# Late weight sums in twos, the late heads' softmax ahead of weight blocks, and probability copies on ScalarE

### What is the reference?

```python
for l in range(DEPTH):                                   # DEPTH = 2
    fq, fk, fv, ff, bq, bk, bv, sq, sk, sv, mq, gate = _in_proj(xp, w_in[l])   # x @ W_in
    logf = jax.nn.log_sigmoid((ff + b_f[l]).astype(jnp.float32))
    sq, sk = _rope(sq, pos_p), _rope(sk, pos_p)          # rotary for group C
    mk, mv = _mem_kv(mem_prompt, w_mem_kv[l])
    outs = (_fox_prompt(fq, fk, fv, logf),               # A: 4 heads, causal, forget gates
            _band_prompt(bq, bk, bv, BAND_PREV, rel_bias[l], None),   # B: 4 heads, chunk band
            _band_prompt(sq, sk, sv, SWA_PREV, None, sinks[l]),       # C: 4 heads on 2 k/v heads
            _cross(mq, mk, mv))                          # D: 4 heads into 256 memory tokens
    xp = _merge(xp, outs, gate, w_out[l], ln_g[l], ln_b[l])
...
def _merge(x, outs, gate, w_out, g, b):
    o = jnp.concatenate([a.reshape(bsz, t, -1) for a in outs], -1) * jax.nn.silu(gate)
    return _layer_norm(ALPHA * x + jnp.einsum('btd,de->bte', o, w_out), g, b)
```

### Which lines change?

It does four things. Where VectorE made `s1`, its low part, `s4`, and its low part, it now makes both sums first and then both low parts; in `first_head` the block `a12` and both sums move there from the function behind it. In the rotary heads `soft_in`, `invert_sums`, `exps` and `scale_probs` stand ahead of some weight blocks which they stood behind. The probability copies `take_probs` of the rotary heads, and of the memory heads that run between the pairs, move from VectorE to ScalarE; those of the last two memory heads of a layer stay on VectorE. In `mem_pair` ScalarE takes the output of the head before ahead of the block `s1`, and the gate's tanh ahead of `s4`.

```diff
 ScalarE
-            def take_probs(g, u, vu):
+            def take_probs(g, u, vu=None):
...
     def mem_pair(a, g, u, l, at):
                 block_hi(a, "a12")
                 copy_product(a)
+                take_late(u - 1, l, at - 1)
                 block_hi(a, "s1")
-                take_late(u - 1, l, at - 1)
-                block_hi(a, "s4")
                 act.wait_ge(c_out, taken(a - 1, "c21"))
                 gate_tanh(u)
+                block_hi(a, "s4")
                 block_hi(a, "a22")
...
                 block_hi(a + 1, "s3")
                 block_hi(a + 1, "s2")
+                take_probs(MEM, u)
...
     def late_head(l, j):
                 block_hi(b + 1, "a11")
+                exps(SWA, u, range(2))
                 block_hi(b + 1, "s3")
-                exps(SWA, u, range(3))
+                exps(SWA, u, range(2, NT))
+                scale_probs(SWA, u)
                 block_hi(b + 1, "s2")
-                exps(SWA, u, range(3, NT))
 
                 block_hi(c, "a12")
-                scale_probs(SWA, u)
...
                 block_hi(c, "s4")
+                take_probs(SWA, u, vu)
                 take_v(vu)
...
                 block_hi(d, "s4")
-                exps(SWA, u + 1, range(2))
+                exps(SWA, u + 1)
                 if j == 0:
                     block_hi(d, "a22")
-                exps(SWA, u + 1, range(2, NT))
                 if j:
                     block_hi(d, "a22")
                     scale_probs(SWA, u + 1)
+                    take_probs(SWA, u + 1)
                     last_head(l, u, kl, dm, at, d)
                     return
                 block_hi(e, "a11")
                 scale_probs(SWA, u + 1)
                 block_hi(e, "s3")
+                take_probs(SWA, u + 1)
                 block_hi(e, "s2")
 VectorE
     def first_head(l, u, kl):
                 block_lo(p, "s2")
+                block_lo(p, "a12")
                 x_sum_low(l, "t1")
+                weight_sum(p, "s1")
+                weight_sum(p, "s4")
                 x_sum_low(l, "t4")
...
     def head(g, l, i, u, vu, kl):
                 block_lo(b, "a12")
                 weight_sum(b, "s1")
+                weight_sum(b, "s4")
                 block_lo(b, "s1")
-                weight_sum(b, "s4")
                 soft_in(g, u, l, i % GH, places=range(2))
...
     def mem_pair(a, u, dst, out, done, kl, src, qn):
                 weight_sum(a, "s1")
+                weight_sum(a, "s4")
                 block_lo(a, "s1")
                 gate_late(u - 1, BD)
-                weight_sum(a, "s4")
                 block_lo(a, "s4")
...
                 block_lo(a + 1, "s3")
-                take_probs(MEM, u)
                 take_product(a, "c21", GA)
...
     def late_head(l, j):
                 block_lo(b, "a12")
                 weight_sum(b, "s1")
+                weight_sum(b, "s4")
+                rope_query(GA, r + 1, u)
                 block_lo(b, "s1")
-                rope_query(GA, r + 1, u)
-                weight_sum(b, "s4")
                 if j:
                     gate_late(u - 1, BD)
+                k_lo(kl, TOK, SWA.cached)
                 block_lo(b, "s4")
-                k_lo(kl, TOK, SWA.cached)
...
                 weight_sum(c, "s3")
+                soft_in(SWA, u, l, j, 0, range(2))
                 block_lo(c, "a11")
                 take_product(b, "c22", GA)
                 take_product(b, "u4", VT)
-                soft_in(SWA, u, l, j, 0, range(2))
+                soft_in(SWA, u, l, j, 0, range(2, NT))
                 block_lo(c, "s3")
+                invert_sums(u)
                 take_product(b, "c12", VT)
-                soft_in(SWA, u, l, j, 0, range(2, NT))
+                weight_sum(c, "s2")
                 take_product(b, "c21", GA)
-                weight_sum(c, "s2")
-                invert_sums(u)
                 block_lo(c, "s2")
 
                 block_lo(c, "a12")
                 weight_sum(c, "s1")
+                weight_sum(c, "s4")
+                gate_early(u)
                 block_lo(c, "s1")
-                gate_early(u)
-                weight_sum(c, "s4")
                 block_lo(c, "s4")
-                take_probs(SWA, u, vu)
...
                 weight_sum(d, "s1")
+                weight_sum(d, "s4")
                 block_lo(d, "s1")
-                soft_in(SWA, u + 1, l, j, 1, range(2))
-                weight_sum(d, "s4")
+                soft_in(SWA, u + 1, l, j, 1)
                 block_lo(d, "s4")
-                soft_in(SWA, u + 1, l, j, 1, range(2, NT))
...
-                take_probs(SWA, u + 1)
...
```

More of the change, by code:

```diff
@@ L1049, in take_probs @@
                     act.wait_ge(pt, 3 * u + b + 1)
-                    act.copy(PT[:, 512 * b:512 * (b + 1)], AB[:, b, :]).then_inc(pte, 1)
+                    w = P * min(4, n - 4 * b)
+                    act.copy(PT[:, 512 * b:512 * b + w], AB[:, b, 0:w]).then_inc(pte, 1)
                 act.wait_ge(pt, 3 * u + 3)
[L1052 to L1055, removed]
+                if n > 8:
+                    act.copy(PT[:, 8 * P:n * P], AB[:, 2, 0:(n - 8) * P])
+                ins = act.copy(PT[:, 10 * P:10 * P + DEC * g.cached], AB[:, 2, 256:256 + DEC * g.cached])
+                if g.own:
+                    ins = act.copy(PT[0:DEC, 10 * P + 2 * DEC:PTW], AB[0:DEC, 2, 320:320 + DEC])
+                ins.then_inc(pte, 1)
+                if vu is not None:
+                    act.copy(V[0:DEC, 4, :], AB[0:DEC, 2, 352:352 + P]).then_inc(vse, 1)
             def take_v(vu):
@@ L1139, in first_head @@
                 block_hi(l * SW_PAIRS, "s2")
+                block_hi(l * SW_PAIRS, "a12")
                 x_sum_hi(l, "t1")
@@ L1162, in after_head @@
                 take_v(vu)
-                block_hi(a, "a12")
                 if i:
+                    block_hi(a, "a12")
                     act.wait_ge(c_out, taken(a - 1, "c21"))
@@ L1741, in first_head @@
                 block_lo(p, "s2")
+                block_lo(p, "a12")
                 x_sum_low(l, "t1")
+                weight_sum(p, "s1")
+                weight_sum(p, "s4")
                 x_sum_low(l, "t4")
             def after_head(i, l, u, a, dst, done):
-                block_lo(a, "a12")
-                weight_sum(a, "s1")
+                if i:
+                    block_lo(a, "a12")
+                    weight_sum(a, "s1")
+                    weight_sum(a, "s4")
+                gate_early(u)
                 block_lo(a, "s1")
-                gate_early(u)
-                weight_sum(a, "s4")
                 block_lo(a, "s4")
@@ L1945, in late_head @@
                 take_product(d, "u3", GA)
+                invert_sums(u + 1)
                 take_product(d, "c11", VT)
                 if j:
-                    invert_sums(u + 1)
                     take_product(d, "c22", GA)
```

### Where does the old version spend its time?

One profiled execution on the slowest core, in us unless ns is written; L12 is line 12 of the kernel. 1 busy time (PEld: TensorE's weight loads), 2 busy tenths in 40 slices (PEclk: granted clock), 3 DMA queues, 4 the chain that ended last, 5 costly groups with the idle time before them and its releaser, 6 DMA issues.

```text
span 1902.0 us, 36207 instructions
## 1 busy us (share of the span) xinstructions
PE 1846.8 (97%) x14704; PEld 1821.2 (96%) x14704; DVE 1485.1 (78%) x2085; ACT 965.3 (51%) x1583; POOL 162.5 (9%) x285
## 2 busy tenths in 40 slices
PE   7999999999999999999999999999999998999996
PEld 6999999999999999999999999999999998999996
DVE  6978887777788886787887777777778888867776
ACT  6455445545445446544573545455554454554444
POOL 0011110000000101000001111000000010100000
PEclk9999999999999999999999999999999999999998
DMA  8623333433323325655664233333332232545563
GB/s 304 225 81 125 123 120 125 125 114 124 103 91 106 110 93 212 220 200 206 219 222 154 77 121 115 118 118 113 109 110 80 95 119 94 181 155 202 198 215 135
DMA packets 71647, 273.83 MB, mean 144 GB/s; under 512 B 10136, under 2 KB 20000, under 8 KB 59184
## 3 DMA queue, kind: packets, MB, share of 16 engines
q1 hardware_dynamic: 44144, 202.12, 31.1%
q0 software_dynamic: 16928, 55.44, 8.7%
q10 hardware_dynamic: 10432, 14.29, 2.1%
HBM read 238.94 MB, written 35.50 MB: 144 GB/s over the span
## 4 chain that ended last, share of the span: by engine, by line
PE 80%; DVE 10%; ACT 5%; issue 4%; DMA 1%; SPq 0%; ACTq 0%; DVEq 0%
PE GB L725 39%; PE GB L637 19%; PE GB L579 8%; PE GB L952 3%; PE AB L708 3%; PE AB L666 3%; DVE WL L1686 2%; ACT WH L1096 2%; DMA WR<-in_wt 1%; PE GB L594 1%; PE AB L677 1%; DVE WR L1675 1%; DVE WR L1671 1%; DVE WR L1679 1%; ACT S L1043 1%
## 5 line engine op out<-in xcount | busy, mean ns | idle before, releaser
L1096 ACT CAST WH<-WR 128x1024 fp32r<-128x1024 f32 x322 | 336.1, 1046 | 479.7 <-DVE WR L1679 141.0
L1686 DVE TENSOR_TENSOR WL<-WR,WH 128x1024 fp32r<-128x1024 f32 x322 | 396.4, 1233 | 184.3 <-ACT WH L1096 182.8
L725 PE MATMUL GB<-XH,WH 128*128 128x272 f32 x1472 | 426.3, 290 | 1.5 <-DVE CS L1699 1.3
L725 PE MATMUL GB<-TLOW,WH 128*128 128x272 f32 x1472 | 424.3, 288 | 0.0
L725 PE MATMUL GB<-XH,WL 128*128 128x272 f32 x1472 | 423.4, 288 | 0.0
L725 PE MATMUL GB<-XL,WH 128*128 128x272 f32 x1472 | 421.0, 290 | 0.0
L725 PEld LDWEIGHTS GB<-XH,WH 128*128 128x128 f32 x1472 | 277.4, 188 | 2.8 <-issue 2.6
L725 PEld LDWEIGHTS GB<-XH,WL 128*128 128x128 f32 x1472 | 277.5, 189 | 0.0
L725 PEld LDWEIGHTS GB<-TLOW,WH 128*128 128x128 f32 x1472 | 277.5, 189 | 0.0
L1012 ACT CAST WH<-WR 128x2048 fp32r<-128x2048 f32 x92 | 175.6, 1908 | 197.7 <-PE GB L637 154.7
L725 PEld LDWEIGHTS GB<-XL,WH 128*128 128x128 f32 x1472 | 274.2, 188 | 0.4
(11 more groups left out here) (281 smaller groups left out, 2910.7 us busy)
## 6 DMA issues: line engine op xcount, KB each, us to landing
WR<-in_wt SPq DMA_DIRECT2D x92, 1024.0 KB, 4.8
WR<-in_wt SPq DMA_DIRECT2D x184, 512.0 KB, 4.2
XR<-out POOLq DMA_DIRECT2D x64, 136.0 KB, 2.7
out<-OY ACTq DMA_DIRECT2D x24, 272.0 KB, 2.2
o_rest<-BD POOLq DMA_DIRECT2D x20, 272.0 KB, 4.4
out<-OY ACTq DMA_DIRECT2D x8, 544.0 KB, 5.7
out<-KT POOLq DMA_DIRECT2D x16, 272.0 KB, 2.4
out<-VT POOLq DMA_DIRECT2D x16, 272.0 KB, 2.4
```

The source lines that it names most:

```text
L725: mm = pe.matmul(out, w[:, k, :], x[:, k, :], start=(k == 0 and i == 0), stop=(k == KS - 1 and i == 2))
L1096: act.copy(weight_block(p, name)[0], weight_source(name)).then_inc(b_hi, 1)
L1686: dve.tensor_tensor(lo_part, weight_source(name), hi_part.bitcast(F32), ALU.subtract).then_inc(b_lo, 1)
```

### How fast was the old version?

| | before |
|---|---|
| time, median of 3 runs | 1904.24 us (1903.35 to 1905.6) |
| time of the profiled execution | 1903.95 us |
| its span | 1902.0 us |
| TensorE matmuls, busy | 1846.8 us (97%) |
| VectorE, busy | 1485.1 us (78%) |
| ScalarE, busy | 965.3 us (51%) |

### Faster or slower?

The kernel now needs 1.1% less time.

The changed kernel takes 1884.52 us (median of 4 runs, 1883.85 to 1884.93) beside 1904.92 us for the kernel before: a ratio of 0.9893, with a 95% interval of 0.9876 to 0.9911. That is 20.4 us less.

A forecast was written before the change was run, and what follows sets the result against it. TensorE was taken to set the time wherever fed, with gains only in late heads where VectorE's chains starve it. About 14 of 18 us there plus one from the pairs gave 1904.24 - 15, about 1889 us, range 1883 to 1898 us.

The forecast's parts named there:

- The direction: Whole kernel: faster by over 0.2% with chance 0.86, within 0.2% 0.09, slower 0.05.
- the heads between the first and the rotary ones (`head`): Forgetting and band heads of layer 1: TensorE busy for all of 307.00 us, so the new order wins nothing there.
- The ceiling: Late heads of both layers: TensorE starved for about 18 us in all, of which about 14 us would be won.
- The stretch of layer 2 that was not read but taken as alike: Late heads, missing sibling of layer 1's first stretch: taken to lose the same 3.55 us of TensorE time.
- the budget by VectorE's time: Stretch from 652 us: three pairs save VectorE some 7 us, two copies some 2.3 us, more than TensorE's 5.42 us loss.
- the softmax ahead of the weight blocks merely helps besides: Late heads: softmax ahead of the weight blocks shortens the 2.8 us wait besides; no separate gain given.
- The one further microsecond: Beyond the late heads' 14 us, one more microsecond was expected from the pairs.
- the fixed order of ScalarE: ScalarE's copies wait for transposes, later casts come late: twelve copies at 1.15 us, nothing won, about 1918 us; slower 0.05.
- crumbs: Memory pairs and first heads: only crumbs to win there, outside the ceiling of about 18 us.

### Why was the prediction right, and what it had wrong?

The main cause of the 20.4 us: at the first rotary head of each pair of heads (four places in the kernel) TensorE no longer waits for the softmax and for the value product's inputs behind it. By the starts of the same matmuls in the two traces this gives 17.3 us: 11.9 before the transposes of the probabilities, 3.9 before the product with the values, and 1.5 that TensorE had lost at half clock (a granted clock of 0.5) behind one of these waits. It takes two edits together. With the softmax put earlier, the transposes start 2.9 to 3.1 us sooner at each place; with the two weight sums made ahead of their low parts in that same pair, the copies are out in time for the value product, so the wait does not come back there. With the softmax alone put back the kernel took 1902.98 us; with the sums put back alone in those four pairs it took 1904.20 us; before the change it took 1904.92 us and after it 1884.52 us.

Not all of what came back in those two kernels is waiting. In the profiled execution with the sums put back TensorE lost 7.6 us at half clock behind the new waits, and in that with the softmax put back 3.1 us, against 1.5 us before the change and nothing after it, all read from the starts of the same matmuls. Without that loss the spans would be some 1900.5 us before, 1894.3 with the sums put back, 1894.9 with the softmax put back, and 1881.5 after (estimates: each span less what the half clock cost). So by waits alone either kernel with one edit undone is some 6 us ahead of the one before, and the other 13 of the 19 us or so take both edits. (The sums in twos without either of the other parts were not run, nor the softmax with the sums in those four pairs alone, so that these two are enough by themselves is not shown.)

Point by point:

- The direction, and 1889 us with a range of 1883 to 1898 us, held: 1884.52 us. That the heads between the first and the rotary ones (`head`), where TensorE was busy all the time, win nothing also held: from the second to the last of those heads the starts of the matmuls keep one distance between the two traces. That the number held is in part luck, since it was reached by a budget that did not hold, as the next two points say.
- The ceiling, 18 us that TensorE had lost in the rotary heads' stretches and of which 14 were to come, was sized too small. The late heads gave 18.1 us net, although the memory pairs lost 1.7 us in them. The stretch of layer 2 that was not read but taken as alike had lost 75.00 - 70.39 = 4.61 us, not 3.55. And the ceiling was read as length minus TensorE's busy time, which hides slow work: in the kernel before, a window from 543.50 to 546.70 us, right behind a wait before the transposes, is all busy at a granted clock of 0.50, and the 1.5 us that this cost came back as well.

```profile
543.50:546.70 3.20, 3.20 (x16) 3.20 (x16) 2.99 (x3) 0.17 (x1) 0.00 (x0) 0.50 0.23 65
...
1450.00:1525.00 75.00, 70.39 (x565) 68.80 (x564) 61.19 (x107) 36.22 (x66) 4.31 (x8) 1.00 0.27 89
```

- The step that failed is the budget by VectorE's time: that three pairs save VectorE 7 us of idle holes behind its sums and two copies 2.3 us, that this is more than TensorE lost, and that the softmax ahead of the weight blocks merely helps besides. The holes did close: in the whole kernel VectorE's waits for the casts of the blocks fell from 182.8 to 113.1 us. But with the holes closed as far (110.4 us, the last row below) and the copies moved, and only the softmax in its old places, the kernel took 1902.98 us: the time that VectorE saved bought some 2 us, or some 6 us without the half clock. The softmax is a condition, and so is one particular pair of sums. With all probability copies back on VectorE the kernel still took 1886.86 us, so moving them was worth 2.3 us net; by the starts of the matmuls 6.8 us won in the rotary heads and 4.1 us lost in the memory pairs.

```profile
DVE WL L1686 <- ACT WH L1096: 182.8, 186, 6.0
DVE WL L1695 <- ACT WH L1101: 113.1, 106, 6.0
DVE WL L1696 <- ACT WH L1101: 110.4, 106, 6.0
```

- The one further microsecond that was expected from the memory pairs and the first heads was wrong in sign for the memory pairs: they lost 1.7 us, since ScalarE's copies stood behind a cast that waited for a weight sum, and the value product came 1.2 us later in each of four pairs. With the copy one step earlier the kernel took 1880.23 us. This is the fixed order of ScalarE that the prediction had named as the way to a slower kernel, priced at 14 us if each of the twelve copies cost 1.15 us; it happened in four of the twelve places.
- The first heads of the layers, counted there as crumbs, gave 2.5 us. No run took that part of the change alone.

### What carries over to other kernels?

Where an engine that sets the time has two waits in a row on the same helpers (here transposes, and two products later the values), taking away the first mostly shows the second: look for the whole run of waits up to the next slack, and change what ends each of them. When work moves to an engine with idle time, it is its place in that engine's order that counts: put it ahead of the instruction whose wait makes the idle time, not behind. And a short wait of TensorE may cost more than its length, because the work behind it can run at half clock and still be shown as busy; read the granted clock of a narrow window behind the wait.

### What did the runs show of the hardware?

TensorE's clock fell behind some of the waits of 2.2 to 3.6 us that stand between stretches of full work, but not behind each of them. It fell behind one of the four of 2.8 us before the transposes in the kernel before, and behind all four of 3.2 us at the value product in the kernel with the sums and the copies put back. In the kernel with four pairs of sums put back, 553 to 560 us, behind a wait of 2.67 us, shows 1.00, and 684.50 to 691.00 us, behind one of 2.72 us, shows 0.51, that is the lower of its two levels, 1.2 GHz. The four waits there cost 11.5 us by themselves and 7.6 us more at half clock behind three of them. The runs of that kernel spread, from 1897.90 us at a mean granted clock of 0.994 to 1906.49 us at 0.991, while the four of the changed kernel, whose late heads are all at 1.00 in the profiled one, lie within 1.1 us of each other. The Trainium skill ("TensorE: Matmul & The Clock Gate", Part 1: The HAM clock gate (the "warmup" mystery)) says that the engine's default is the half rate and that activity releases it, and that the moment of the release varies from run to run. The trace agrees with the first, by the 0.51 behind a wait and the 1.00 again from 691.50 us on, when TensorE had been busy; the spread fits the second, but no run here shows that moment from one execution to the next.
